# Value half of a gated MLP's up projection with the tokens stationary and turned back, and six weight tiles moved ahead in the load queue

## The edit

The value half is formed the other way round. The 22 value tiles are taken in six groups (five of 4, one of 2). For a group, a load tile no longer holds all 1024 input rows of 128 columns, but a quarter (half) of the input rows of all 512 (256) columns. The own tokens' gained activations, split into HXH and HXL, are stationary, and the weight columns, split by ACT (val_hi) and DVE (val_lo), move: 3 matmuls for each of the 8 blocks of input rows, into one bank with the tokens on the partitions. ACT copies that bank out (val_out), PE turns it back with 128x128 transposes (val_turned), after the first gate of the next group, and DVE multiplies it with RS and the gate (product). Gates stay plain fp32 matmuls, two in a bank and evicted together. tanh, silu, the product and its split are done per group, and the rounding of the product moves from DVE to ACT (act_hi). The split buffers lie over buffers that are free by then.

In SyncE's list up tiles 0 to 3 are issued behind o tile 3 and wait for y_mm 3 instead of o_mm; up tiles 4 and 5 stand behind o tile 5 (o_mm as before); o tiles 6 and 7 follow. A gate's slot is free when PE has used it, a value's when DVE has split it.

```diff
-            for i in range(2 * NF):
-                pe.wait_ge(*((E("x_new"), KT + i + 5) if i < 4 else (E("up_out"), i - 3)))
-                got(pe, R_UP + i)
...
-                    mm = pe.matmul(tail_bank(i)[:, 0:NO - c0], weights(R_UP + i)[:, k, :], HX[:, k, c0:NO], start=k == 0, stop=k == KT - 1)
+            def gate(f):
+                if f < 2:
+                    pe.wait_ge(E("x_new"), KT + 5 + f)
+                elif f >= 4 and f % 2 == 0:
+                    pe.wait_ge(E("fg"), f // 2 - 1)
+                got(pe, ring_of_gate(f))
...
+                    mm = pe.matmul(gate_bank(f), weights(ring_of_gate(f))[:, k, :], HX[:, k, :], start=k == 0, stop=k == KT - 1)
                 mm.then_inc(E("w_used"), 1)
+            def val(j):
+                if j == 0:
+                    pe.wait_ge(E("x_lo"), KT + 2)
+                elif j == 1:
+                    pe.wait_ge(E("x2_rs"), 2)
+                else:
+                    pe.wait_ge(E("v_out"), 3 * KT + j - 1)
+                width = OWN * GROUPS[j][2]
+                each = T // width
+                for q in range(KT // each):
+                    i = 4 * j + q
+                    pe.wait_ge(E("w_lo"), 5 + i + 1)
+                    hi, lo = val_weights(i)
+                    for c in range(each):
+                        k, cols = each * q + c, slice(width * c, width * c + width)
+                        mm = split_matmuls(val_bank(j)[:, 0:width], HXH[:, k, :], HXL[:, k, :], hi[:, cols], lo[:, cols], k == 0, k == KT - 1)
+                    mm.then_inc(E("v_mm"), 1)
+            def val_turned(j):
+                pe.wait_ge(E("v_out"), 3 * KT + j + 1)
...
+                for i in range(GROUPS[j][2]):
+                    mm = pe.transpose(turned_bank(j)[:, P * i:P * i + P], VTOK[:, j % 2, P * i:P * i + P], IDN)
+                mm.then_inc(E("t_tr"), 1)
+            for j, f0, n in GROUPS:
+                for f in range(f0, f0 + n):
+                    gate(f)
+                    if f == 1:
+                        x_sum_of_squares(1)
+                    if j and f == f0:
+                        val_turned(j - 1)
+                val(j)
...
+            val_turned(GROUPS[-1][0])
...
             x_squares(1)
+            act.wait_ge(E("gained"), 2 * KT)
+            act.activation(HXH[:], HX[:, :, HALO:NO], ACT.Copy).then_inc(E("x_hi"), 1)
+            val_hi(0)
+            val_hi(1)
             x_rstd(1)
...
+            for j, f0, n in GROUPS:
+                if j:
+                    val_out(j - 1)
+                    val_hi(4 * j)
+                    val_hi(4 * j + 1)
+                if j > 1:
+                    act_hi(j - 1)
+                conv_start(f0)
+                conv_start(f0 + 1)
+                if n == 4:
+                    val_hi(4 * j + 2)
+                    val_hi(4 * j + 3)
+                    conv_start(f0 + 2)
+                    conv_start(f0 + 3)
+                gate_tanh(j)
...
+            for j, f0, n in GROUPS:
+                if j:
+                    val_lo(4 * j)
+                    product(j - 1)
+                    val_lo(4 * j + 1)
+                gates_out(f0)
+                conv_taps(f0)
+                conv_taps(f0 + 1)
+                if n == 4:
+                    val_lo(4 * j + 2)
+                    gates_out(f0 + 2)
+                    val_lo(4 * j + 3)
+                if j > 1:
+                    act_lo(j - 1)
+                if n == 4:
+                    conv_taps(f0 + 2)
+                    conv_taps(f0 + 3)
+                silu(j)
+            product(GROUPS[-1][0])
+            act_lo(GROUPS[-1][0])
...
-            for i in (0, 5, 3, 1, 2, 4, *range(6, R_END)):
+            for i in (0, 5, 3, 1, 2, 4, *range(6, R_O + EARLY_AT), *range(R_UP, R_UP + EARLY), *range(R_O + EARLY_AT, R_O + 6),
+                      *range(R_UP + EARLY, R_UP + MORE_SLOTS), R_O + 6, R_O + 7, *range(R_UP + MORE_SLOTS, R_END)):
                 s, _, before = place(i)
                 if before is None:
-                    sp.wait_ge(E("o_mm"), KT)
+                    sp.wait_ge(*((E("y_mm"), 3) if i < R_UP + EARLY else (E("o_mm"), KT)))
```

More of the change, by code:

```diff
@@ L85, with ring_of_gate, ring_of_val @@
 W_DOWN = W_KV + N_KV
+GROUPS = [(j, 4 * j, min(4, NF - 4 * j)) for j in range(-(-NF // 4))]
+def ring_of_gate(f):
+    return R_UP + 2 * f
+def ring_of_val(i):
+    return R_UP + 2 * i + 1
 def ring_of_item(n):
@@ L195, in build_program @@
         XO = sb("x_gain", [P, KT, NX])
+        K_AT = here()
         K = sb("fox_k", [P, 2, T])
@@ L198, in build_program @@
         U_OWN = PRE + 6
+        U_AT = here()
         U = sb("conv_in", [P, 3, U_W])
@@ L251, in build_program @@
         HX, QT, OT, SQ = (take(n, [P, KT, NO]) for n in ("gained", "xa_q", "xa_o", "squares"))
-        FG, FY, FT, FV = (take(n, [P, 2, NO]) for n in ("gate", "conv", "tanh", "val"))
         RS, RSG = take("rstd_x", [P, NO]), take("rstd_gate", [P, NO])
+        take = over(V_AT + 4 * KT * NO)
+        HXH = take("own_hi", [P, KT, OWN], F32R)
+        take = over(V_AT + 2 * 4 * KT * NO)
+        HXL = take("own_lo", [P, KT, OWN], F32R)
+        take = over(X_AT + 5 * 2 * TB)
+        WVH, WVL = take("val_w_hi", [P, 3, T], F32R), take("val_w_lo", [P, 3, T], F32R)
+        take = over(K_AT)
+        WVH3, WVL3 = take("val_w_hi3", [P, T], F32R), take("val_w_lo3", [P, T], F32R)
+        take = over(U_AT)
+        FG, FY = take("gate", [P, 2, 2, NO]), take("conv", [P, 2, 4, OWN])
+        FT, FV = take("tanh", [P, 4, OWN]), take("val", [P, 4, OWN])
+        take = over(SMALL_AT)
+        VTOK = take("val_tok", [P, 2, 512])
         OUT = nc.alloc_sbuf_tensor_at("out_sb", [OWN, D], F32, offset=V_AT)
@@ L271, in build_program @@
         ow = lambda name: OW[:, OWNED.index(name), :]
-        slot = lambda i: RING[:, place(i)[0], :] if place(i)[0] < SLOTS else RING2[:, place(i)[0] - SLOTS, :]
+        slot = lambda i: RING[:, place(i)[0], :] if place(i)[0] < SLOTS else RING2[:, MORE_AT[place(i)[0] - SLOTS], :]
         weights = lambda i: slot(i).rearrange("p (k c) -> p k c", k=KT)
@@ L1286, in down_hi @@
                 act.activation(DWH[:, f % DOWN_SLOTS, :], slot(R_DOWN + f), ACT.Copy).then_inc(E("down_hi"), 1)
[L1288 to L1295, removed]
+            for j, f0, n in GROUPS:
[13 more added lines that the diff above has]
+                gate_tanh(j)
+            val_out(GROUPS[-1][0])
+            act_hi(GROUPS[-1][0])
+            down_hi(DOWN_PLAIN)
             for f in range(DOWN_PLAIN + 1, NF):
@@ L1355, in dve_tail @@
             residual(1, P_LNF)
+            dve.wait_ge(E("x_hi"), KT + 2)
+            dve.tensor_tensor(HXL[:], HX[:, :, HALO:NO], HXH[:].bitcast(F32), ALU.subtract).then_inc(E("x_lo"), 1)
+            for i in range(2):
+                dve.wait_ge(E("w_hi"), 4 + i + 1)
+                dve.tensor_tensor(val_weights(i)[1], slot(ring_of_val(i)), val_weights(i)[0].bitcast(F32), ALU.subtract).then_inc(E("w_lo"), 1)
             dve.wait_ge(E("x2_rs"), 2)
@@ L1365, in down_lo, with val_lo @@
                 dve.tensor_tensor(DWL[:, s, :], slot(R_DOWN + f), DWH[:, s, :].bitcast(F32), ALU.subtract).then_inc(E("down_lo"), 1)
[L1367 to L1379, removed]
+            def val_lo(i):
+                dve.wait_ge(E("w_hi"), 4 + i + 1)
+                hi, lo = val_weights(i)
+                dve.tensor_tensor(lo, slot(ring_of_val(i)), hi.bitcast(F32), ALU.subtract).then_inc(E("w_lo"), 1)
@@ new lines, in gates_out, with conv_taps @@
+            def gates_out(f):
+                dve.wait_ge(E("w_used"), NW + 3 * KT + f + 2)
+                if f >= 4:
+                    dve.wait_ge(E("fy"), f - 2)
+                both_gates = PS[4 + f // 2 % 2][:, 0:2 * NO].rearrange("p (a b) -> p a b", a=2)
+                dve.tensor_tensor(FG[:, f // 2 % 2, :, :], both_gates, RSG[:].unsqueeze(1).to_broadcast([P, 2, NO]), ALU.mult).then_inc(E("fg"), 1)
+            def conv_taps(f):
+                g, y = FG[:, f // 2 % 2, f % 2, :], FY[:, f // 4 % 2, f % 4, :]
+                w = lambda tap: PAR[:, P_FW.start + 3 * f + tap:P_FW.start + 3 * f + tap + 1]
@@ L1389, in dve_tail, with silu @@
-                link(dve.scalar_tensor_tensor(y, y, 0.5, FV[:, s, 0:OWN], ALU.mult, ALU.mult))
-                link(dve.tensor_copy(ABH[:, f, :], y))
-                dve.tensor_tensor(ABL[:, f, :], y, ABH[:, f, :].bitcast(F32), ALU.subtract).then_inc(E("act_done"), 1)
+            def silu(j):
+                y = FY[:, j % 2, 0:GROUPS[j][2], :]
+                dve.wait_ge(E("ft"), j + 1)
+                dve.scalar_tensor_tensor(y, FT[:, 0:GROUPS[j][2], :], 1.0, y, ALU.add, ALU.mult).then_inc(E("gates"), 1)
@@ new lines, in product @@
+            def product(j):
+                n = GROUPS[j][2]
+                y, turned = FY[:, j % 2, 0:n, :], turned_bank(j)[:, 0:P * n].rearrange("p (a b) -> p a b", a=n)
+                dve.wait_ge(E("t_tr"), 12 + j + 1)
```

(11 more changed lines are left out.)

62 lines of the change are left out of this document (50 added, 12 removed).

## The computation

```
def conv_glu_ffn(h, w_up, conv_w, conv_b, w_down):
    gate, val = jnp.split(h @ w_up, 2, axis=-1)
    gate = causal_depthwise_conv(gate, conv_w, conv_b)
    return (jax.nn.silu(gate) * val) @ w_down
```

## Where the time went without the edit

| | us |
|---|---|
| median of 3 runs (lowest, highest) | 470.88 (470.68, 471.0) |
| the profiled execution | 470.28 |
| its span, slowest core (all cores 467.2 to 468.5) | 468.5 |
| PE busy in it | 455.7 |

### One profiled run, no edit

One profiled execution on the slowest core, in us unless ns is written; L12 is line 12 of the kernel. 1 busy time (PEld: TensorE's weight loads), 2 busy tenths in 40 slices (PEclk: granted clock), 3 DMA queues, 4 the chain that ended last, 5 costly groups with the idle time before them and its releaser, 6 DMA issues.

```text
span 468.5 us, 8310 instructions; the slowest of 8 cores (467.2 to 468.5 us)
## 1 busy us (share of the span) xinstructions
PE 455.7 (97%) x3442; PEld 401.8 (86%) x3442; DVE 270.2 (58%) x525; ACT 160.3 (34%) x296; POOL 108.7 (23%) x82
## 2 busy tenths in 40 slices
PE   4999999999999999999999999999999999999996
PEld 2667688889989999998998779997899999999685
DVE  3594699987163400466975854263534566566684
ACT  4652545232006302447013033332313222223472
POOL 0035034300062222232376830124020000000000
PEclk9999999999999999999999999999999999999999
DMA  8797101111990111152122322985179999999871
GB/s 209 203 262 288 46 1 47 45 45 51 264 280 36 46 46 46 45 159 70 47 91 94 132 91 71 301 254 178 54 212 321 347 341 312 332 330 350 256 254 45
DMA packets 22165, 77.32 MB, mean 165 GB/s; under 512 B 2606, under 2 KB 3248, under 8 KB 22128
## 3 DMA queue, kind: packets, MB, share of 16 engines
q1 hardware_dynamic: 21952, 76.79, 52.1%
q10 hardware_dynamic: 144, 0.00, 0.0%
q0 software_dynamic: 32, 0.00, 0.0%
HBM read 76.26 MB, written 0.52 MB: 164 GB/s over the span
## 4 chain that ended last, share of the span: by engine, by line
PE 91%; DVE 4%; DMA 2%; issue 1%; ACT 1%; SPq 0%; DVEq 0%; ACTq 0%
PE psum L1195 17%; PE psum L1801 16%; PE psum L1802 15%; PE psum L1803 15%; PE psum L1103 8%; PE psum L1884 5%; DMA ring<-xT 2%; PE psum L1160 1%; PE psum L1209 1%; DVE key_max L999 1%; PE psum L599 1%; PE psum L1117 1%; PE psum L1181 1%; PE psum L408 1%; PE psum L641 1%
## 5 line engine op out<-in xcount | busy, mean ns | idle before, releaser
L1488 POOL TENSOR_SCALAR w_hi<-ring 128x1024 fp32r<-128x1024 f32 x28 | 30.9, 1103 | 199.2 <-PE psum L1803 115.8
L1490 POOL TENSOR_TENSOR w_lo<-ring,w_hi 128x1024 fp32r<-128x1024 f32 x28 | 70.4, 2514 | 2.3
L1801 PE MATMUL psum<-x_hi,w_hi 128*128 128x512 f32 x128 | 53.2, 416 | 7.2 <-DVE w_lo L1632 5.8
L1801 PE MATMUL psum<-w_hi,x_hi 128*128 128x256 f32 x192 | 54.2, 282 | 0.0
L1802 PE MATMUL psum<-w_lo,x_hi 128*128 128x256 f32 x192 | 53.6, 279 | 0.0
L1803 PE MATMUL psum<-w_hi,x_lo 128*128 128x256 f32 x192 | 53.6, 279 | 0.0
L1803 PE MATMUL psum<-x_hi,w_lo 128*128 128x512 f32 x128 | 51.6, 403 | 0.0
L1802 PE MATMUL psum<-x_lo,w_hi 128*128 128x512 f32 x128 | 51.6, 403 | 0.0
L1195 PE MATMUL psum<-gained,more_ring 128*128 128x128 f32 (+1 forms) x384 | 43.7, 275 | 0.0
L1195 PEld LDWEIGHTS psum<-gained,more_ring 128*128 128x128 f32 x384 | 43.3, 191 | 0.0
L1801 PEld LDWEIGHTS psum<-x_hi,w_hi 128*128 128x128 f32 x128 | 24.5, 192 | 17.6 <-DVE w_lo L1632 5.8
(11 more groups left out here) (361 smaller groups left out, 886.9 us busy)
## 6 DMA issues: line engine op xcount, KB each, us to landing
ring<-wall SPq DMA_DIRECT2D x96, 512.0 KB, 5.6
more_ring<-wall SPq DMA_DIRECT2D x36, 512.0 KB, 10.3
ring<-xT SPq DMA_DIRECT2D x7, 512.0 KB, 6.5
ring<-wall SPq DMA_DIRECT2D x2, 384.0 KB, 8.6
const<-consts SPq DMA_DIRECT2D x1, 646.5 KB, 10.3
x_own<-xown SPq DMA_DIRECT2D x1, 532.0 KB, 8.8
ring<-xT SPq DMA_DIRECT2D x2, 256.0 KB, 4.0
out<-out_sb SPq DMA_DIRECT2D x2, 256.0 KB, 2.2
```

The lines of the kernel that those rows point to most:

```text
L1488: pool.tensor_scalar(hi, slot(ring), 1.0, 1.0, ALU.mult, ALU.mult).then_inc(E("w_rounded"), 1)
L1490: pool.tensor_tensor(lo, slot(ring), hi.bitcast(F32), ALU.subtract).then_inc(E("w_split"), 1)
L1801: pe.matmul(out, hi_w, hi_x, start=first, stop=False, **form)
```

## A guess before measuring

PE was taken to bound the up stage, before and after. Removing 39.36 us, adding 33.18, 0.1 of waiting and 0.1 for late semaphores gave -6.0 us, so 464.9 us, range 464.0 to 468.4.

## Measured

New time over old: 0.9877, so faster.

The median fell from 470.96 us (before, run alongside) to 465.2 us (465.0 to 465.47): a ratio of 0.9877, 95% interval 0.9865 to 0.9888. One of the five executions took 517.94 us, with the cores of one die at a clock of 0.85 to 0.90; it and its like count in the medians, but not in ranges and ratios. The forecast was 464.9 us. The profiled execution took 465.0 us around a span of 463.1 us, against 470.28 around 468.5.

The account below looks back on a forecast made before the run.

Parts of the forecast that it names:

- PE's sum: PE in the up stage: 39.36 us of value matmuls removed, 33.18 added in split matmuls and transposes, saving 6.18 us.
- rival D: Split matmuls or transposes on PE cost more than in their rows: saving only 2 to 4 us, 467 to 469; chance 0.08.
- DVE's round: DVE's work per full value group: 12.86 us against PE's 13.19, so DVE keeps up with 0.33 us to spare.
- rival A: DVE does not overlap its operations: round 13.58 us, 0.39 over PE's, saving 4.8 us, 466.1 us; chance 0.16.
- B, slower: DVE's round becomes the bound, each join costing 0.15 us: round 14.93 us, 473.6 us in all; chance 0.06.
- The ends of the stage: Up stage's first and last groups: no PE wait in the first, about 0.1 us before the last value tile.
- the early loads: Six up tiles moved ahead in SyncE's queue: costed at nothing, only a reserve; 58 tiles have 103 us, 1.78 us each.
- rival C: Weights run late: below 295 GB/s over the stage supply counts, below 280 the gain is gone, about 471 us; chance 0.04.

Follow-up runs that it names:

- e1: Changed kernel with each of the 22 transposes that turn the value tiles back made twice: 467.58 us, 2.5 us over the changed kernel.
- e2: Changed kernel with DVE waiting for the end of each of its operations in the group loop before the next: 468.16 us, 3.4 us over the changed kernel.
- e4: Changed kernel with DVE making the product's first multiplication three times in each group: 470.4 us, 5.4 us over the changed kernel.
- e3: Changed kernel with DVE making the product's first multiplication twice in each group: 466.62 us, 1.7 us over the changed kernel.
- e5: Changed kernel with the old order of loads, up tiles 0 to 5 behind all o tiles: 469.24 us, 4.4 us over the changed kernel.
- e6: Kernel before with only the changed kernel's load list, waits and slots: 470.62 us, ratio 1.0001 to the kernel before.
- e8: Changed kernel without early loads, as in e5, but first eight up tiles asked for in order of use: 468.69 us, 3.6 us over the changed kernel.

## Review

### Why the prediction came out as it did

- *PE's sum*: shown. The form's price (5.59 forecast, 5.56 measured), the turns (0.11 each; e1), the unchanged gates. Of the rival D nothing came: no value tile cost PE a late semaphore but one.
- *DVE's round*: the mechanism right, the size a little off: 12.86 forecast, 12.65 measured, ten joins of about -0.08 us in a group where nine were counted, and 0.74 us ahead of the first low half where 0.77 were. e2 to e4 show that this margin decides. The rival A did not come: the join shown is -0.09 us, and e2 is about what the time would be without such joins. The Trainium skill, "VectorE: DVE Perf Modes", Terms, has the rule by which A held, that the next operation cannot issue until the pipe is empty. The changed kernel's timeline does not agree with it, by that -0.09 us.
- *B, slower*: its joins of 0.15 us did not come, but DVE's round can become the bound. e4, with 1.4 us more on DVE in 13 us, is level with the kernel before; 4.6 us of its loss are DVE's, and the clock that fell on the slowest core after PE's wait adds to them.
- *The ends of the stage*: in the first group PE waits for nothing, as worked out. The last value tile was 0.2 us late (the piece of 0.32 us where 0.12 is usual), 0.1 was forecast. e3 shows that it is the place where any lag of DVE is paid.
- *The step that failed*: "I cost the early loads at nothing: the ring covers them, and they are only a reserve." They carry 4.4 us of the 5.8 (e5, to about 1 us), though they gain nothing alone (e6). The working compared 58 tiles in 103 us, a mean rate, with the supply. The supply was never short in the mean; what was short was the first eight tiles, since the new order wants four gates within 5.4 us and ACT wants each value tile ahead of PE. The new use order was in the diff, and I priced its matmuls but not its due times. So the condition put to the rival C (under 295 GB/s over the stage) was the wrong one too: from 347 to 360 us core 0 of e5 moved 296 GB/s and waited, and the cores of the changed kernel moved 288 to 322 and did not. The forecast of the whole change was not hurt, as the loads are part of it, and that is luck: the working held them for a reserve and would have come to the same number without them. A forecast of the first half alone would have been some 4 us too low.

### What to carry to other kernels

When a change reorders the use of streamed tiles, write down for the first ring's worth of them when each is asked for, lands and is wanted; a mean rate over the stage says nothing there. A gain of one part may be there only with another that measures as nothing alone, so test both ways round. Price the helper engines by their whole round, and look at the last, shortest group for the lag that the others hide.

### What was not expected of the hardware

A wait of PE can be paid twice. In e5 (core 0) and e8 (core 3), PE stood for 3.1 and 2.1 us, and its granted clock then lay at or near 0.5 for 4 us or more, about 3 us lost after the 3.1 of waiting. It does not follow each time. Core 2 of e5 (windows, columns as above):

```profile
359.00:361.00 2.00, 0.15 (x1) 0.15 (x2) 1.83 (x5) 1.39 (x3) 0.00 (x0) 1.00 1.00 305
361.00:363.00 2.00, 2.00 (x18) 1.95 (x19) 0.71 (x2) 0.91 (x1) 0.00 (x0) 1.00 1.02 326
```

PE was busy 0.15 of 2 us there, a wait of 1.96 us in all, and the clock stayed at 1.00; the core ended at 466.0 us. In e4 a wait of 2.1 us on all eight cores was followed by a lower clock on three of them and not on the other five. So after some 2 us without work it can go either way, and what decides it no run here shows. The Trainium skill, "TensorE: Matmul & The Clock Gate", Part 1, has 1.2 GHz as the clock of the array when the engine is idle. Core 0 of e5 agrees with it after its 3.1 us. It is not always the same core that comes late: in the next run of e5 core 1 was the slowest, at 470.4 us, and core 0 took 463.4. The time reported is that of the slowest of eight, so a supply with no lead is paid at its worst and not at its mean. What makes the landings of one core late in one run was not tried and stays open.
